# Eight cores, hybrid gated-delta layer: the weights of the own-token products become the stationary operand, in four column groups, in plain float32

## The edit

All products of own tokens are computed the other way round: each 128 x 1024 weight piece is the stationary operand, 32 columns at a time in the four column groups of the array, and the 76 own rows are streamed, in plain float32. One piece takes 8 x 4 matmuls of 128 x 32 by 76. Results lie by features (128 x 8 x 76), so the turns between products go, and gates, norms and residuals work in that layout. The hi/lo splits of the tail's weights and activations go (the splits for k and v stay). The freed places go to the ring, which has 20 places in the late part instead of 13. The modulation rows are no longer spilled to HBM and spread over rows; TensorE turns them into columns (`TX`). The sum of squares over features is made by a matmul with ones, and the result is turned to tokens at the end.

```diff
-MORE_RAW, MORE_PARTS = 7, 4
+
+MORE_RAW = 8 + 2 * PARTS
...
-        [sb(f"raw_{i}", [P, D], at=r_hn + i * D * 4)[:, :] for i in range(MORE_RAW)]
+        [sb(f"raw_{i}", [P, D], at=at)[:, :]
+         for i, at in enumerate([r_hn + i * D * 4 for i in range(8)] + [r_ring + (RAW + i) * D * 4 for i in range(2 * PARTS)])]
...
-    SPLIT = [i for i in range(N_PIECES) if stream[i][0] == WEIGHT and (stream[i][1] in (B_K, B_V) or stream[i][1] >= B_WA)]
-    N_SPLIT = len(SPLIT)
+    SPLIT = [i for i in range(N_PIECES) if stream[i][0] == WEIGHT and stream[i][1] in (B_K, B_V)]
...
-    MIX_UNITS = ("PC", "A2", "PH", "A3", "TPCH", "PB", "A4", "Z", "A5", "TPB", "GA", "A6", "TSZ", "A7", "GB")
+    MIX_UNITS = ("PC", "A2", "PH", "A3", "PB", "A4", "Z", "A5", "GA", "A6", "A7", "GB", "TX")
...
-        def rows_step(out, b, k, lhs, start, stop, halves=(0, 1)):
-
-            w = piece(pos(b, k))
+        def rows_step(out, b, k, act, start, stop, halves=(0, 1)):
+
+            w = piece(pos(b, k))[0]
             for h in halves:
-                last = exact(out[0:R, h, :], in_parts(lhs, [p[:, HALVES[h]] for p in w]), start, stop)
+                for f in range(4):
+                    for c in fourth:
+                        last = T_.matmul(out[c, h, f * R:(f + 1) * R], w[:, (4 * h + f) * P + c.start:(4 * h + f) * P + c.stop],
+                                         act[:, k, :], start=start and f == 0, stop=stop, skip_group_check=True)
             if 1 in halves:
...
-        def turn(src, out, tiles=range(KT)):
-            for f in tiles:
-                last = T_.transpose(out[:, f // 4, f % 4 * R:f % 4 * R + R], src[0:R, f * P:(f + 1) * P], ident[0:R, 0:R])
-            return last
+        def turn_own():
+
+            out = pair("TX")
+            pe.wait_ge(S["own_in"], 16)
+            for f in range(KT):
+                T_.transpose(out[:, f // 4, f % 4 * R:f % 4 * R + R], x_own[0:R, f * P:(f + 1) * P], ident[0:R, 0:R])
+            pe.wait_ge(S["rows2_in"], 16 * 4)
+            T_.transpose(out[:, 0, 400:400 + NV2], vrows[0:NV2, 2, :], ident[0:NV2, 0:NV2])
+            pe.wait_ge(S["mods_done"], 1)
+            sel = ident[:, :].rearrange("p (q r) -> p q r", q=4)[:, :, 0:len(MOD_ROWS)]
+            for b in range(2):
+                last = T_.matmul(out[:, b, 320:320 + 4 * len(MOD_ROWS)].rearrange("p (q r) -> p q r", q=4),
+                                 mod_sum[:, b * P:(b + 1) * P], sel, start=True, stop=True)
+            last.then_inc(S["x_turned"], 1)
...
-                rows_step(pair(u), MIX_BLOCK[u], k, [own_h[:, k, :]], k == 0, k == KT - 1)
-            elif u[0] == "T":
-                src, of = {"TPCH": (pch, "PH"), "TPB": (pb, "PB"), "TSZ": (sz, "Z")}[u]
-                taken(pe, of)
-                turn(src, pair(u)).then_inc(S["turned"], 1)
...
+        def squares_total(signal, done):
+
             for h in range(2):
-                pe.wait_ge(S[done], h + 1)
-                turn(src, pair(u), range(4 * h, 4 * h + 4)).then_inc(S[signal], 1)
+                pe.wait_ge(S[signal], h + 1)
+                for f in range(4 * h, 4 * h + 4):
+                    for c in half:
+                        last = T_.matmul(B3[c, 0:R], ones_m[:, :], sqT[:, f, :], start=f == 0, stop=f == KT - 1)
+            last.then_inc(S[done], 1)
 
 
         pe.wait_ge(S["u_ready"], 1)
-        product("WA", B_WA, u_hl, lambda: o_turn(NCH - 1), 3)
-        pe.wait_ge(S["og_ready"], 1)
-        product("WB", B_WB, og_hl, by_halves=True)
-        turn_halves("TYM", ym, "ym_done", "ym_turned")
-        product("WO", B_WO, ym_hl, wait="ym_split", by_halves=True)
+        product("WA", B_WA, uT, lambda: o_turn(NCH - 1), 3)
+        pe.wait_ge(S["og_done"], 1)
+        product("WB", B_WB, ogT, by_halves=True)
+        product("WO", B_WO, ymT, wait="ym_done", by_halves=True)
         pe.wait_ge(S["s_done"], NCH + 1)
         pe.wait_ge(S["tails_a"], 1)
         T_.transpose(B2[0:NT_Q + NT_A, 0:P], tails[:, :], ident[:, :]).then_inc(S["tail_t"], 1)
-        turn_halves("THN", hn2, "hn2_done", "h2_turned")
-        product("F0", B_FF1[0], h_hl, wait="h2_split")
-        product("F1", B_FF1[1], h_hl, lambda: f_turn(0))
-        ff2(0, lambda: f_turn(1))
-        product("F2", B_FF1[2], h_hl)
-        ff2(1, lambda: f_turn(2))
-        product("F3", B_FF1[3], h_hl)
-        ff2(2, lambda: f_turn(3))
+        squares_total("sq2_done", "ss2_done")
+        product("F0", B_FF1[0], h2T, wait="h2_done")
+        product("F1", B_FF1[1], h2T)
+        ff2(0)
+        product("F2", B_FF1[2], h2T)
+        ff2(1)
+        product("F3", B_FF1[3], h2T)
+        ff2(2)
         ff2(3, by_halves=True)
+        squares_total("sq3_done", "ss3_done")
+        unit_start("Y")
+        for h in range(2):
+            pe.wait_ge(S["yT_done"], h + 1)
+            for f in range(4 * h, 4 * h + 4):
+                last = T_.transpose(pair("Y")[0:R, h, f % 4 * P:(f % 4 + 1) * P], h2T[:, f, :], ident[:, :])
+            last.then_inc(S["y_turned"], 1)
...
-            elif u in ("PC", "PB", "Z", "GA", "GB"):
-                out, func, scale = {"PC": (pch, ACT.Copy, 1.0), "PB": (pb, ACT.Copy, 1.0), "Z": (sz, ACT.Silu, 1.0),
-                                    "GA": (tA, ACT.Tanh, 0.5), "GB": (tB, ACT.Tanh, 0.5)}[u]
+            elif u in ("PC", "Z", "GA", "GB"):
+                out, func, scale = {"PC": (pchT[:, :, 2:2 + R], ACT.Copy, 1.0), "Z": (szT[:, :, :], ACT.Silu, 1.0),
+                                    "GA": (gaT[:, :, :], ACT.Tanh, 0.5), "GB": (gbT[:, :, :], ACT.Tanh, 0.5)}[u]
                 block_ready(act, MIX_BLOCK[u])
-                AC(out[0:R, :], row_pair(u), func, scale=scale).then_inc(free(u), 1)
+                AC(feature_pairs(out), turned(pair(u)), func, scale=scale).then_inc(free(u), 1)
...
+        def row_rstd(ready, squares, total, name):
+
             for h in range(2):
-                act.wait_ge(S[signal], h + 1)
-                AC(out[:, 4 * h:4 * h + 4, :], turned(pair(u))[:, h], ACT.Copy, scale=scale).then_inc(S[name], 1)
-
-        def row_rstd(at, ready, name):
-
-            for h, c in enumerate(HALVES):
                 act.wait_ge(S[ready], h + 1)
-                ch.link(AC(pch[0:R, c], x_own[0:R, c], ACT.Square, accum_out=stat[0:R, at:at + 1]))
-                if h == 0:
-                    ch.link(AC(stat[0:R, at + 3:at + 4], stat[0:R, at:at + 1], ACT.Identity, bias=bias[0:R, 2:3], scale=1.0 / D))
-            ch.link(AC(stat[0:R, at + 1:at + 2], stat[0:R, at:at + 1], ACT.Ln, bias=stat[0:R, at + 3:at + 4], scale=1.0 / D))
-            AC(stat[0:R, at + 2:at + 3], stat[0:R, at + 1:at + 2], ACT.Exp, scale=-0.5).then_inc(S[name], 1)
+                AC(half_of(sqT, h), half_of(x1T, h), ACT.Square).then_inc(S[squares], 1)
+            act.wait_ge(S[total], 1)
+            ch.link(AC(rs[:, :], B3[:, 0:R], ACT.Ln, bias=bias[:, 2:3], scale=1.0 / D))
+            AC(rs[:, :], rs[:, :], ACT.Exp, scale=-0.5).then_inc(S[name], 1)
...
-                TT(pch[0:R, :], row_pair(u), pch[0:R, :], ALU.mult).then_inc(free(u), 1)
-            elif u == "TPCH":
-
-                taken(dve, u)
+                ch.link(TT(feature_pairs(pchT[:, :, 2:2 + R]), turned(pair(u)), feature_pairs(pchT[:, :, 2:2 + R]), ALU.mult))
+                V_.memset(stat[:, 21:22], 0.0).then_inc(free(u), 1)
...
-            for h, c in enumerate(HALVES):
+            for h in range(2):
                 half_ready(h, n, b)
-                ch.link(TT(tmp[0:R, c], src[0:R, h, :], gate[0:R, c], ALU.mult))
-                TT(x_own[0:R, c], x_own[0:R, c], tmp[0:R, c], ALU.add).then_inc(S[ready], 1)
+                ch.link(TT(half_of(tmpT, h), turned(src)[:, h], spread(mods(gate), h), ALU.mult))
+                TT(half_of(x1T, h), half_of(x1T, h), half_of(tmpT, h), ALU.add).then_inc(S[ready], 1)
                 dve.wait_ge(S[ready], h + 1)
-                last = TT(tmp[0:R, c], x_own[0:R, c], scale[0:R, c], ALU.mult)
-            return last
-
-
-        dve.wait_ge(S["gains_in"], 16 * 16)
-        taken(dve, "A7")
-        ch.link(TT(mod_sum[:, :], mod_sum[:, :], gain_mul[:, :], ALU.mult))
-        TT(mod_sum[:, :], mod_sum[:, :], gain_add[:, :], ALU.add).then_inc(S["mods_done"], 1)
-
-        splits(B_WA, 5)
+                ch.link(TT(half_of(tmpT, h), half_of(x1T, h), spread(mods(scale), h), ALU.mult))
+
+        def normed(shift, done):
+
+            for h in range(2):
+                ch.link(TT(half_of(h2T, h), half_of(tmpT, h), rs[:, :].unsqueeze(1).to_broadcast([P, 4, R]), ALU.mult))
+                TT(half_of(h2T, h), half_of(h2T, h), spread(mods(shift), h), ALU.add).then_inc(S[done], 1)
...
-        splits(B_F11, 6)
-        relu_square(0)
-        splits(B_F20, 3)
-        f_rest(0)
-        splits(B_F20, 6)
...
+        for q in range(4):
             dve.wait_ge(S["relu_sb"], q + 1)
-            TT(frelu[q % 2][0:R, :], frelu[q % 2][0:R, :], row_pair(f"F{q}"), ALU.mult).then_inc(free(f"F{q}"), 1)
-
-        def f_rest(q):
```

(213 more changed lines are left out.)

138 lines of the change are left out of this document (30 added, 108 removed).

## What the kernel has to compute

```python
h  = rmsnorm(x, norm1_g) * (1 + scale1) + shift1          # scale, shift, gate: silu(c) @ ada_w + ada_b
proj = h @ w_in                                            # pb, pc, ph, q, k, v, z, a, bb, ga, gb
ya = (pb * causal_dwconv(pc * ph, past, conv_a_w)) @ w_a_out
o  = gated_delta_rule(silu(conv4(q, k, v)), ...)           # 8 heads, chunks of 64 tokens, a state handed on
yb = (rmsnorm(o, out_norm_g) * silu(z)) @ w_b_out
x  = x + gate1 * ((sigmoid(ga) * ya + sigmoid(gb) * yb) @ w_o)
h  = rmsnorm(x, norm2_g) * (1 + scale2) + shift2
x  = x + gate2 * (square(relu(h @ w_ff1)) @ w_ff2)         # 1024 -> 4096 -> 1024
y  = rmsnorm(x, final_norm_g) * (1 + scale_f) + shift_f
```

## Where the time went without the edit

| what | value |
|---|---|
| time, median of 3 runs | 577.02 us |
| profiled execution: span of the slowest core | 565.4 us (cores 555.0 to 565.4) |
| PE / PEld / DVE / ACT / POOL busy | 497.0 / 319.6 / 321.6 / 225.3 / 71.7 us |
| chain that ended last | PE 55%, DVE 18%, DMA 16%, issue 5%, ACT 4% |
| HBM read | 125.88 MB, mean 224 GB/s |
| matmuls with their weight loads | 4801 |
| mean granted TensorE clock, core 7 | 0.947 |

### One profiled run, no edit

How to read it: one execution, slowest core, us unless ns; L and a number is a source line. 1 busy time by engine, 2 the same in 40 slices (tenths; PEclk the granted TensorE clock), 3 DMA queues, 4 the chain that set the end, 5 groups by cost and what they waited for, 6 DMA issues and landing times.

```text
span 565.4 us, 11298 instructions; the slowest of 8 cores (555.0 to 565.4 us)
## 1 busy us (share of the span) xinstructions
PE 497.0 (88%) x4801; PEld 319.6 (57%) x4801; DVE 321.6 (57%) x449; ACT 225.3 (40%) x350; POOL 71.7 (13%) x133
## 2 busy tenths in 40 slices
PE   0756979999999899999799998989989769999993
PEld 0514937778778664546445464555555446666651
DVE  0007653465578746613383227313779989988793
ACT  4733442464355112000101030021388568877671
POOL 6406200020000320041004200320011000000000
PEclk9966898989999899999799999999999889999998
DMA  8997580554463029599647967789479999999960
GB/s 218 319 311 226 164 247 0 153 167 150 149 224 102 31 88 345 172 231 319 248 140 220 313 190 276 189 245 352 151 227 276 333 333 329 323 328 341 338 234 22
DMA packets 46911, 127.55 MB, mean 226 GB/s; under 512 B 4409, under 2 KB 19138, under 8 KB 46862
## 3 DMA queue, kind: packets, MB, share of 16 engines
q1 hardware_dynamic: 43524, 121.06, 66.6%
q0 software_dynamic: 1664, 4.52, 3.0%
q10 hardware_dynamic: 1674, 1.26, 1.0%
HBM read 125.88 MB, written 0.94 MB: 224 GB/s over the span
## 4 chain that ended last, share of the span: by engine, by line
PE 55%; DVE 18%; DMA 16%; issue 5%; ACT 4%; SPq 1%; DVEq 0%; ACTq 0%
PE gp L680 31%; DMA raw<-in_w_ff 6%; DMA ada_w<-in_ada_w 6%; DVE w_lo L1356 6%; PE dp L866 4%; DMA raw<-in_w_in 4%; PE dp L680 3%; DVE acc L1396 3%; PE gp L698 3%; PE dp L875 2%; ACT w_hi L1111 2%; DVE xT L1381 2%; PE dp L877 2%; PE dp L912 1%; PE dp L900 1%
## 5 line engine op out<-in xcount | busy, mean ns | idle before, releaser
L1356 DVE TENSOR_TENSOR w_lo<-raw,w_hi 128x1024 fp32r<-128x1024 f32 x104 | 123.2, 1219 | 47.4 <-ACT w_hi L1111 46.4
L1111 ACT ACTIVATE w_hi<-raw 128x1024 fp32r<-128x1024 f32 x104 | 107.0, 1055 | 50.6 <-DMA raw<-in_w_in 24.8
L680 PE MATMUL gp<-raw,own_h 128*76 128x512 f32 x192 | 94.6, 615 | 4.8 <-issue 2.5
L1508 DVE TENSOR_TENSOR mm<-mm,dp 128x256 f32<-128x256 f32 x36 | 13.7, 418 | 83.6 <-PE dp L877 83.6
L680 PE MATMUL gp<-hn_hi,w_hi 128*128 128x512 f32 x128 | 54.0, 422 | 1.0 <-DVE w_lo L1356 1.0
L680 PE MATMUL gp<-hn_lo,w_hi 128*128 128x512 f32 x128 | 52.4, 410 | 0.0
L680 PE MATMUL gp<-hn_hi,w_lo 128*128 128x512 f32 x128 | 52.4, 409 | 0.0
L1204 ACT ACTIVATE p<-dp 128x256 f32<-128x256 f32 x20 | 7.8, 389 | 105.8 <-PE dp L866 105.8
L1396 DVE SCALAR_TENSOR_TENSOR acc<-xp,vecs,acc 128x512 f32<-128x512 f32 (+1 forms) x72 | 46.8, 650 | 2.6
L680 PEld LDWEIGHTS gp<-raw,own_h 128*76 128x76 f32 x192 | 24.7, 147 | 36.1 <-issue 31.4
L600 POOL TENSOR_TENSOR nb<-at,lvl 128x512 f32<-128x512 f32 x20 | 25.5, 1282 | 56.0 <-PE dp L866 28.4
(11 more groups left out here) (273 smaller groups left out, 790.5 us busy)
## 6 DMA issues: line engine op xcount, KB each, us to landing
raw<-in_w_in SPq DMA_DIRECT2D x72, 512.0 KB, 7.2
raw<-in_w_ff SPq DMA_DIRECT2D x64, 512.0 KB, 16.0
raw<-in_ada_w SPq DMA_DIRECT2D x32, 512.0 KB, 9.2
ada_w<-in_ada_w SPq DMA_DIRECT2D x16, 512.0 KB, 15.9
raw<-in_final_ada_w SPq DMA_DIRECT2D x16, 512.0 KB, 7.0
raw<-in_w_a_out SPq DMA_DIRECT2D x8, 512.0 KB, 13.2
raw<-in_w_b_out SPq DMA_DIRECT2D x8, 512.0 KB, 4.5
raw<-in_w_o SPq DMA_DIRECT2D x8, 512.0 KB, 13.5
```

The costliest lines, as they stand in the source:

```text
L680: last = T_.matmul(out, lhs, rhs, start=start and n == 0, stop=stop and n == len(pairs) - 1)
L1111: AC(hi_at[part_place[f]], raw_at[raw_place[i]], ACT.Copy).then_inc(S["hi_done"], 1)
L1356: TT(lo_at[p], raw_at[raw_place[SPLIT[f]]], hi_at[p].bitcast(F32), ALU.subtract).then_inc(S["lo_done"], 1)
L1508: last = TT(m, m, cols(dp[:, 2 + t, 0:n * HP * CH], l, t), ALU.add)
```

## Forecast, written ahead of the run

TensorE was taken to bound the recurrence, the weight stream the tail: recurrence end 380 us plus tail 109 is 489, with the end a span of 501, plus 8 for gaps 509, plus 11.6 to time 521 us; range 503 to 558.

## Timing with the edit

Run time went up by 17.1%.

The changed kernel takes 675.69 us (median of 4 runs, 670.6 to 680.08) against 576.88 us: a ratio of 1.1715, 95% interval 1.1619 to 1.1812. The forecast was 521 us, range 503 to 558. The profiled execution has a span of 673.7 us (core 4). In some executions further down the cores of one die ran at a lower clock, and the times compared here are those of the others.

The account below looks back on a forecast made before the run.

Parts of the forecast that it names:

- a piece (128 rows of a weight by 1024 columns, 64 records) costs 1.1 us of TensorE: Own-token products: four column groups run side by side with loads hidden; 1.0 us a piece by columns, taken as 1.1.
- the strongest rival: Small records, recurrence and tail: a floor of 29 ns each makes a piece 1.9 us, some 604 us; slower had chance 0.08.
- this cost is what a piece takes: Recurrence: pieces at 1.1 us instead of 1.94; 48 pieces save about 40 us of TensorE, some 5 to 10 us return.
- the recurrence would end near 380 us instead of 413: Recurrence: about 40 us saved on TensorE, less 5 to 10 us of returning waits, ends it near 380 us.
- the tail would be bound by the weight stream, 1.6 us a piece, helped by a ring of 20 places instead of 13: Tail: gains only from pieces fetched ahead; with 20 places full, 68 pieces remain at 1.6 us, 109 us.
- the small gains (no splits, no turns, a shorter chain between products): Outside the piece costs: the forecast gave these no size; last matmuls and end stay about as long, 12 us before.

## Looking back

### Why the prediction was wrong

The main cause: TensorE ran out of instructions. The change raises its matmul records from 4801 to 12798, each with a load, and the instruction packets from 38 to 100. In the tail the engine worked 2.31 us on 256 instructions (128 records and their loads) and then stood still, for 1.16 us with the weight queue empty and for up to 4.1 us while weights streamed; in all it was idle for 125.8 us with nothing to wait for, 7.2 us before. These stops fall in the middle of weight pieces, where no weights are waited for. Four runs bear it out. With two column groups of 64, half the records for the same sums, the kernel took 578.1 us instead of 675.4. With a quarter of the tail's weight bytes loaded the stops stayed (635.3 us), so they are not late weights. With 128 columns streamed instead of 76, 68% more array work, it took only 682.6 us, and 1024 records ran without a stop once they lasted longer than their supply. With one group of 128, a quarter of the records, issue idle was 8.3 us, though that kernel was slow for another reason, most of its tail at half clock (729.7 us).

Point by point:

- That a piece (128 rows of a weight by 1024 columns, 64 records) costs 1.1 us of TensorE, since four groups run side by side and hide their loads: right at the full clock. 64 records take 1.15 us inside the recurrence, 128 take 2.31 us in the tail, 18 ns each. The floor that was named as the strongest rival, 29 ns a record from loads of 64 columns, does not exist for these records: between two stops they start closer.
- That this cost is what a piece takes: this is the step that failed. The forecast priced the columns and the loads and gave the instructions themselves no price. They mostly came at 256 in 3.47 us, 1.73 us a piece, where no weights streamed, and more slowly beside the weight stream: from the first tail matmul at 469.3 us to the last at some 662 us the 88 pieces took 2.19 us each, low clock in places included.
- That the recurrence would end near 380 us instead of 413: it ended at 469. Of TensorE's issue idle 59.6 us lie between 180 and 480 us. The clock adds to it: it was 0.80 to 0.83 there, 0.94 to 1.00 before. Estimated from the stretches, 217 busy us at 0.82 instead of 0.97 are some 34 us. The two together are about the 89 us by which the recurrence ended late. The forecast had no term for the clock. A piece at the low clock shows as 2.07 us for 64 records instead of 1.26 us. That the stops brought the clock down was not tried alone; in the run with 128 columns streamed, with fewer stops, the slowest core's clock was 0.918 instead of 0.860.
- That the tail would be bound by the weight stream, 1.6 us a piece, helped by a ring of 20 places instead of 13: wrong for this kernel, where the stream had a share of 0.76 and 235 GB/s. The stream was ready to do more: with two groups it reached a share of 1.00 at 332 GB/s on one core.
- That the small gains (no splits, no turns, a shorter chain between products) help: they are there, VectorE is busy 111 us less, and off the path.
- The strongest way to slower, that floor of 29 ns, gave 604 us. Its side was right and its mechanism was not: a fixed cost of each record in the array, in place of a supply that the engine outruns. The measured 676 us lies 72 us beyond it because the tail went at 34 ns a record and because the stops, and a lower clock with them, also struck the recurrence.

The Trainium skill ("Runtime: NRT & Kernel Launch", section Instruction fetch mechanics) has instructions refilled in 16 KiB blocks of 256, with the cost of a block's end "mostly hidden". This case's trace agrees on the block (100 packets for 1.64 MB, stops after 128 matmul records and 128 loads) and not on the hiding: 1.16 us of nearly every 3.47 us were idle even with the weight queue empty.

What stays open: how the time of an instruction fetch splits between its own latency and its wait among weight packets; whether the stops brought the clock down; and what the idle time put down to issue inside the recurrence is, where it stands before matmuls of other lines (27.3 us of the 125.8 us), which no run took apart.

### What to carry to other kernels

Count the instructions of a rewrite as well as its columns. Here TensorE was fed 256 instructions, 128 matmul records with their loads, in about 3.5 us with the weight queue empty and in 3.7 to 6 us beside the weight stream (share some 0.7), so that matmul records shorter than 27 ns on average (about 34 ns over the whole tail) bought nothing. A wider tile with fewer, longer records was then the better cut though it did the same array work, but only up to 64 columns: two groups of 64 took 578.1 us, no less than the kernel before (576.1 us beside it), and the full 128 columns 729.7 us. And idle time put down to "issue" that comes back after a fixed number of records points to the instruction queue: look at its packets before blaming data.

### What the runs showed of the hardware that was not expected

- Instruction supply had a pace: with the weight queue empty, one 16 KB packet for every 128 matmul records with their loads, and these mostly 3.47 us apart (once 4.02). Records long enough, 27.5 ns each, ran 1024 in a row without a stop.
- For the same products and the same 76 columns streamed, only full-width loads cost time: at the full clock 64 records of 128 x 32 by 76 take 1.15 us, 32 records of 128 x 64 take 1.11 us, and 16 records of 128 x 128 take 1.94 us. That the loads of different column groups hide behind each other's matmuls is the reading of this, not shown by itself.
- With full-width loads and 76 columns streamed TensorE was granted half its clock, 1.2 GHz, from about 500 us to the end (0.50 in every stretch up to 700 us), although the trace shows it busy for 100% of that time. Ahead of it 24 pieces had run at 1.00 without a stop, followed by a few us of norm. A busy engine in the trace is thus no promise of the full clock.
